# Rotary swap by matmul, triangular inverses later and inside the scan, and output weights loaded in one piece

### What is the reference?

```python
def rope_axis(x, ang):
    cos = jnp.cos(ang).astype(x.dtype)[:, None, None, :]
    sin = jnp.sin(ang).astype(x.dtype)[:, None, None, :]
    x1, x2 = jnp.split(x, 2, axis=-1)
    return jnp.concatenate([x1 * cos - x2 * sin, x2 * cos + x1 * sin], axis=-1)
...
# gdn_chunked: chunks of tokens, per direction

    kc, vc, gc, bc = chunks(k), chunks(v), chunks(g), chunks(beta)
    Gc = jnp.cumsum(gc, axis=-1)
    diff = Gc[..., :, None] - Gc[..., None, :]
    idx = jnp.arange(CHUNK)
    strict = idx[:, None] > idx[None, :]
    dec_strict = jnp.where(strict, jnp.exp(jnp.where(strict, diff, 0.0)), 0.0)
    a_mat = jnp.eye(CHUNK, dtype=f32) + bc[..., None] * jnp.einsum('nbhid,nbhjd->nbhij', kc, kc) * dec_strict
    rhs = jnp.concatenate([(bc * jnp.exp(Gc))[..., None] * kc, bc[..., None] * vc], axis=-1)
    sol = lax.linalg.triangular_solve(a_mat, rhs, left_side=True, lower=True, unit_diagonal=True)
    w, ub = sol[..., :dk], sol[..., dk:]
    kd = kc * jnp.exp(Gc[..., -1:] - Gc)[..., None]
    g_last = jnp.exp(Gc[..., -1])[..., None, None]
...
        def step(s, xs):
            w_n, ub_n, kd_n, gl_n, qd_n, aqk_n = xs
            u = ub_n - jnp.einsum('bhcd,bhde->bhce', w_n, s)
            o = jnp.einsum('bhcd,bhde->bhce', qd_n, s) + jnp.einsum('bhij,bhje->bhie', aqk_n, u)
            return gl_n * s + jnp.einsum('bhcd,bhce->bhde', kd_n, u), o

        s_fin, o = lax.scan(step, s0, (w, ub, kd, g_last, qd, aqk))
...
# the layer's mixing
    q_l = rope_2d(q.reshape(B, L, DA_HEADS, 2, DA_D), ang_row, ang_col)
    k_l = rope_2d(k.reshape(B, L, DA_HEADS, 2, DA_D), ang_row, ang_col)
...
    o_gdn = gdn_output(o_gdn_l, gate, gdn_norm_g)
    x_new = x + gt1 * (jnp.concatenate([o_da, o_gdn], axis=-1) @ w_out)
```

### What was edited?

Three things are done together. In the attention projection the partner channels come from a product with a constant signed permutation matrix on TensorE, into PSUM, in place of VectorE's shuffle; the sign moves from the sine table to the matrix. In the delta-rule stage VectorE starts group 0's inverse only after all units are built, and does the first 15 columns of group 1 ahead of the scan and the other 15 within its steps 0 and 1; group 2's transposed copy moves to the end of step 5, and its DMAs are issued together after step 6's rows. The output weights are loaded in one DMA in the gating stage, where TensorE no longer multiplies the first half of the contraction for the first two token tiles; these products are made in the output projection.

```diff
@@ -52,10 +52,14 @@
     t = np.arange(L)
     pos = np.where(axis[:, None] == 0, t[None, :] // 64, t[None, :] % 64)
     ang = pos.astype(np.float32) * inv.astype(np.float32)[:, None]
+    swap = np.zeros((P, P), np.float32)
+    for m in range(P):
+        first = (m % 32) < 16
+        swap[m + 16 if first else m - 16, m] = -1.0 if first else 1.0
+    parts["swap"] = swap
     parts["eps"] = np.full((P, 1), EPS, np.float32)
     parts["causal"] = np.where(col <= row, 0, big)
-    sign = np.where((d % 32) < 16, -1.0, 1.0)
-    rope = {"cos": np.cos(ang), "sin": sign[:, None] * np.sin(ang)}
+    rope = {"cos": np.cos(ang), "sin": np.sin(ang)}
     names, at, arrays = {}, 0, []
     for name, a in parts.items():
         names[name] = (at, a.shape[1])
@@ -282,7 +286,6 @@
     rope = A.take("rope", 2, L)
     raw = A.take("raw", 3, 512)
     tmp = A.take("rope_tmp", 2, 512)
-    partner = [(p + 16) % 32 for p in range(32)]
     w_in = e.in_["w_in"][0].rearrange("(k p) n -> p k n", p=P)
     NC = 8
     wm, acc, row = A.take("w_rows", 2, KD, 512), A.take("row_acc", 2, 512), A.take("row_out", 2, 512)
@@ -301,7 +304,7 @@
     first = {c: min(i for i, t in enumerate(tasks) if t[1] == c) for c in range(3)}
     last_of = {c: max(i for i, t in enumerate(tasks) if t[1] == c) for c in range(3)}
     roped = [i for i, t in enumerate(tasks) if t[0] in "qk" and t[3] >= LC]
-    s_rope, s_mm, s_raw, s_done, s_own = (e.sem(f"dap_{n}") for n in ("rope", "mm", "raw", "done", "own"))
+    s_rope, s_mm, s_raw, s_swap, s_done, s_own = (e.sem(f"dap_{n}") for n in ("rope", "mm", "raw", "swap", "done", "own"))
     with nc.Block() as block:
         @block.sync
         def _(sp):
@@ -326,6 +329,12 @@
 
         @block.tensor
         def _(pe):
+            def swap(r):
+                pe.wait_ge(s_raw, roped[r] + 1)
+                if r >= 2:
+                    pe.wait_ge(s_done, r - 1)
+                nc.tensor.matmul(e.ps[:, 4 + r % 2, :], e.const("swap"), raw[:, r % 3], start=True, stop=True).then_inc(s_swap, 1)
+
             def row_sum(c):
                 pe.wait_ge(s_acc, c + 1)
                 if c >= 2:
@@ -347,6 +356,7 @@
                                                start=(k == 0), stop=(k == KD - 1))
                 ins.then_inc(s_mm, 1)
                 while done < len(roped) and roped[done] < i:
+                    swap(done)
                     if done % 2 and done >= 3:
                         row_sum(done // 2 - 1)
                     done += 1
@@ -407,11 +417,10 @@
                 o = s - LC
                 dst = e.qT[:, m, o:o + n] if kind == "q" else e.kT[:, m, s:s + n]
                 dve.wait_ge(s_raw, i + 1)
-                nc.vector.stream_shuffle(tmp[:, 1], raw[:, r % 3], partner).then_inc(s_own, 1)
                 nc.vector.tensor_tensor(tmp[:, 0], raw[:, r % 3], rope[:, 0, o:o + n], ALU.mult).then_inc(s_own, 1)
-                dve.wait_ge(s_own, 3 * r + 2)
-                nc.vector.tensor_tensor(tmp[:, 1], tmp[:, 1], rope[:, 1, o:o + n], ALU.mult).then_inc(s_own, 1)
-                dve.wait_ge(s_own, 3 * r + 3)
+                dve.wait_ge(s_swap, r + 1)
+                nc.vector.tensor_tensor(tmp[:, 1], e.ps[:, 4 + r % 2, :], rope[:, 1, o:o + n], ALU.mult).then_inc(s_own, 1)
+                dve.wait_ge(s_own, 2 * r + 2)
                 nc.vector.tensor_tensor(dst, tmp[:, 0], tmp[:, 1], ALU.add).then_inc(s_done, 1)
                 row_part(r)
                 if r % 2 and r >= 3:
@@ -941,9 +950,6 @@
     P6 = A.take("f_p6", GH, 64)
     Gs, Ts, Bi, Kd, Eg, _ = (e.g_small[:, i] for i in range(6))
     groups = ((0, 4), (4, 8), (8, TA))
-    e.w_o = A.tensor[:, A.words - KD * D:A.words].rearrange("p (k n) -> p k n", n=D)
-    e.s_wo = e.keep_sem("or_wo")
-    FIRST = 14
     rows_d = e.rows_d
     e.gate_dram = nc.dram_tensor("gate_scratch", (GH, P, L), F32).ap()
     blk_d, inv_d, invt_d = (nc.dram_tensor(f"gd_{n}", (3, P, 1024), F32).ap() for n in ("blk", "inv", "invt"))
@@ -1022,14 +1028,12 @@
                 sp.wait_ge(blk_st[g], 128)
                 sp.dma_start(BK[g % 2][0:n], blk_d[g, 0:n].rearrange("u (r c) -> u r c", c=32)).then_inc(blk_ld[g], 16)
 
-            def inverses_out(g):
-                n = 8 * GH * (groups[g][1] - groups[g][0])
+            def inverses(g):
+                lo, hi = groups[g]
+                n = 8 * GH * (hi - lo)
                 sp.wait_ge(passed, g + 1)
                 sp.dma_start(inv_d[g, 0:n].rearrange("u (r c) -> u r c", c=32), BK[g % 2][0:n]).then_inc(inv_st[g], 16)
                 sp.dma_start(invt_d[g, 0:n].rearrange("u (r c) -> u r c", c=32), BT[0:n]).then_inc(inv_st[g], 16)
-
-            def inverses_in(g):
-                lo, hi = groups[g]
                 sp.wait_ge(inv_st[g], 32)
                 for d in range(2):
                     straight, turn = (inv_d, invt_d) if d == 0 else (invt_d, inv_d)
@@ -1054,8 +1058,7 @@
                 for d in range(2):
                     aqk_rows(s, d)
             sp.wait_ge(zeroed, 1)
-            inverses_out(0)
-            inverses_in(0)
+            inverses(0)
             sp.wait_ge(gate_mm, 8)
             for s in range(TC):
                 for d in range(2):
@@ -1065,20 +1068,13 @@
                 for d in range(2):
                     eg_rows(s, d)
             sp.wait_ge(zeroed, 2)
-            inverses_out(1)
-            inverses_in(1)
+            inverses(1)
             for s in range(4, TA):
-                if s == 7:
-                    inverses_out(2)
                 for d in range(2):
                     eg_rows(s, d)
                     aqk_rows(s, d)
-                if s == 7:
-                    inverses_in(2)
-                if s == 8:
-                    for i in range(2):
-                        sp.wait_ge(gate_st[i], 16 * GH)
-                    sp.dma_start(e.w_o[:, 0:4], e.in_["w_out"][0].rearrange("(k p) n -> p k n", p=P)[:, 0:4]).then_inc(e.s_wo, 16)
+                if s == 6:
+                    inverses(2)
 
         @block.gpsimd
         def _(pool):
@@ -1397,32 +1393,26 @@
                                                op0=ALU.mult, op1=ALU.mult).then_inc(nb, 1)
                 if (n + 1) % 8 == 0:
                     turn(n // 8)
-                if n == FIRST:
-                    inverse_begin(0)
-                if n >= FIRST:
-                    inverse_columns(0, 2 * (n - FIRST), 2 * (n - FIRST) + 2)
-            inverse_columns(0, 2 * (2 * TA - FIRST), 18)
             turn(2)
-            inverse_columns(0, 18, 30)
+            inverse_begin(0)
+            inverse_columns(0, 0, 30)
             inverse_end(0)
             inverse_begin(1)
-            inverse_columns(1, 0, 10)
             dve.wait_ge(gate_mm, 2 * GH)
             for d in range(2):
                 nc.vector.memset(S[:, d, 0], 0.0).then_inc(state[d], 1)
+            inverse_columns(1, 0, 8)
             for d in range(2):
                 key_product(0, d)
-            inverse_columns(1, 10, 30)
-            inverse_end(1)
+            inverse_columns(1, 8, 15)
             for s in range(TA):
                 lat = s >= TC
                 for d in range(2):
                     c = chunk[d][s]
                     dve.wait_ge(r_mm[d], s + 1)
                     TT(KT[:, eg_slot(s, d)], e.gvt[:, c].rearrange("p (h n) -> p h n", h=GH), bank(d), ALU.subtract).then_inc(r_in[d], 1)
-                if s == 5:
-                    dve.wait_ge(third, 61)
-                    inverse_end(2)
+                if s < 2:
+                    inverse_columns(1, 15 + 8 * s, 19 + 8 * s)
                 for d in range(2):
                     dve.wait_ge(k_mm[d], s + 1)
                     dve.wait_ge(gs[d], s + 1)
@@ -1441,6 +1431,13 @@
                         dve.wait_ge(adec[d], s + 1 - TC + 1)
                         dve.wait_ge(kq_mm[d], s + 1 - TC + 1)
                         TT(v, v, bank(2 + d), ALU.mult).then_inc(aqk[d], 1)
+                if s < 2:
+                    inverse_columns(1, 19 + 8 * s, min(23 + 8 * s, 30))
+                if s == 1:
+                    inverse_end(1)
+                elif s == 5:
+                    dve.wait_ge(third, 61)
+                    inverse_end(2)
     A.give("f_rows", "f_bk0", "f_bk1", "f_bt", "f_tb", "f_tmp", "f_ptmp", "f_xta", "f_xtb", "f_go", "f_eg", "f_kt", "f_kd", "f_u", "f_state", "f_gs", "f_p5", "f_p6",
            "g_small", "gqT", "gkT", "gvt")
 
@@ -1454,8 +1451,7 @@
     gn = A.take("gdn_norm", 1)
     e.rows, e.g2 = A.take("rows", 4, D), A.take("norm2", D)
     e.w_r, e.s_wr = A.take("w_r", KD, NE), e.keep_sem("or_wr")
-    A.take("w_o", KD, D, high=True)
-    assert A.used["w_o"][1] == A.words
+    e.w_o, e.s_wo = A.take("w_o", KD, D, high=True), e.keep_sem("or_wo")
     e.s_rows2, e.s_g2 = e.keep_sem("go_rows"), e.keep_sem("go_g2")
     sq = A.take("gsq", 2, GH * GD)
     ss = A.take("gss", TL, GH)
@@ -1468,7 +1464,7 @@
```

(28 more changed lines are left out.)

### Where does the old version spend its time?

One profiled execution on the slowest core, in us unless ns is written; L12 is line 12 of the kernel. 1 busy time (PEld: TensorE's weight loads), 2 busy tenths in 40 slices (PEclk: granted clock), 3 DMA queues, 4 the chain that ended last, 5 costly groups with the idle time before them and its releaser, 6 DMA issues. The chain is left out here.

```text
span 3681.8 us, 32940 instructions
## 1 busy us (share of the span) xinstructions
PE 3437.5 (93%) x12628; PEld 1788.6 (49%) x12628; DVE 1530.7 (42%) x2841; ACT 748.2 (20%) x1454; POOL 560.1 (15%) x437
## 2 busy tenths in 40 slices
PE   6999999987996799999978999899999999999999
PEld 3446655546943344444434664355444444444444
DVE  3727853665445100000008568999223312221510
ACT  2005632433521000000002223233301101001000
POOL 0003420025700000000000020144200222221000
PEclk8999999988997899999998999999999999999999
DMA  6400000034344688888843032122223011110400
GB/s 243 166 10 24 1 13 23 24 103 111 92 149 177 243 316 321 316 315 317 318 148 146 0 68 89 55 66 69 103 69 109 29 46 46 46 42 22 154 23 35
DMA packets 199730, 427.52 MB, mean 116 GB/s; under 512 B 71465, under 2 KB 125897, under 8 KB 186769
## 3 DMA queue, kind: packets, MB, share of 16 engines
q1 hardware_dynamic: 190162, 394.11, 30.9%
q0 software_dynamic: 8272, 29.38, 2.6%
q10 hardware_dynamic: 1152, 2.10, 0.2%
HBM read 380.50 MB, written 43.88 MB: 115 GB/s over the span
## 5 line engine op out<-in xcount | busy, mean ns | idle before, releaser
L1863 PE MATMUL psum<-arena 128*128 128x512 f32 x1536 | 669.0, 593 | 2.7 <-DVE arena L1946 1.3
L3276 PE MATMUL psum<-arena 128*128 128x512 f32 x1232 | 533.8, 596 | 4.3 <-DVE arena L3334 3.4
L1863 PEld LDWEIGHTS psum<-arena 128*128 128x128 f32 x1536 | 288.8, 190 | 360.2 <-issue 357.1
L3276 PEld LDWEIGHTS psum<-arena 128*128 128x128 f32 x1232 | 235.5, 191 | 302.2 <-issue 296.7
L3430 PE MATMUL psum<-arena 128*128 128x512 f32 x528 | 226.9, 592 | 3.6 <-PEq L3249 3.6
L741 PE MATMUL psum<-arena 128*128 128x512 f32 (+1 forms) x512 | 198.3, 540 | 1.1 <-PEq L451 1.1
L2901 PE MATMUL psum<-arena 128*128 128x512 f32 x416 | 191.1, 602 | 3.7 <-ACT arena L2963 3.3
L2407 DVE TENSOR_SCALAR_CACHE_REDUCE arena<-arena 128x1024 f32<-128x1024 f32 (+2 forms) x192 | 173.6, 942 | 2.6 <-PEq L2480 0.8
L3430 PEld LDWEIGHTS psum<-arena 128*128 128x128 f32 x528 | 99.7, 189 | 130.9 <-issue 130.6
L2990 POOL TENSOR_SCALAR arena<-arena 128x128 f32<-128x128 f32 (+7 forms) x64 | 112.9, 1776 | 327.9 <-DVE arena L3026 327.9
L2151 PE MATMUL psum<-arena 128*128 128x512 f32 (+1 forms) x384 | 161.2, 580 | 0.0
(11 more groups left out here) (515 smaller groups left out, 4629.6 us busy)
## 6 DMA issues: line engine op xcount, KB each, us to landing
arena<-in_w_gate_dram SPq DMA_DIRECT2D x32, 2048.0 KB, 7.5
arena<-in_w_up_dram SPq DMA_DIRECT2D x32, 2048.0 KB, 9.1
arena<-in_w_down_dram SPq DMA_DIRECT2D x32, 2048.0 KB, 8.2
arena<-in_w_mod_dram SPq DMA_DIRECT2D x12, 2048.0 KB, 9.5
arena<-gd_rows SPq DMA_DIRECT2D x56, 256.0 KB, 3.9
arena<-in_w_in_dram SPq DMA_DIRECT2D x22, 512.0 KB, 4.7
arena<-in_w_ffn_gate_dram SPq DMA_DIRECT2D x11, 1024.0 KB, 5.3
arena<-in_w_ffn_up_dram SPq DMA_DIRECT2D x11, 1024.0 KB, 5.3
```

Source lines behind the costliest of these rows:

```text
L1863: ins = nc.tensor.matmul(ps[:, banks + j, :], lhs[:, k], W[n][:, h, k % 4, j * 512:(j + 1) * 512], start=(k == 0), stop=(k == KD - 1))
L3276: ins = nc.tensor.matmul(out(q), left[:, k], right[:, k], start=first and k == 0, stop=last and k == 3, skip_group_check=not first)
```

### How long did it take before?

| | us |
|---|---|
| median of 3 runs | 3686.19 |
| lowest, highest | 3683.62, 3686.19 |
| profiled execution, its own time | 3683.62 |
| its span | 3681.8 |
| TensorE busy in the span | 3437.5 (93%) |
| VectorE busy | 1530.7 (42%) |
| ScalarE busy | 748.2 (20%) |
| GpSimd busy | 560.1 (15%) |

### What happened to the run time?

The kernel now needs 1.3% more time.

| | before | after |
|---|---|---|
| median, us | 3686.19 (4 runs) | 3732.94 (4 runs) |
| lowest, highest | 3683.62, 3693.80 | 3731.02, 3739.34 |
| span of the profiled execution | 3681.8 | 3729.1 |
| mean granted clock | 0.966 | 0.963 |

The change makes the kernel slower by 46.75 us; the ratio is 1.0127, 95% interval [1.0107, 1.0146]. The two spans differ by 47.3 us. Cut at records of the same line in each kernel, they differ as follows; each number is a difference of two start times in the timelines (of a start and the span's end in the last row). The two profiled executions took 3683.62 and 3731.01 us.

The account below looks back on a forecast made before the run. The prediction took the bound to differ by stage, with TensorE always busy in the attention projection. It summed 13.8 us (swap), 10 us (output projection) and 5 us (delta-rule stage) to 29 us over 3686.2: 3715 us, range 3705 to 3726.

Parts of the forecast that it names:

- the third term: Delta-rule stage: scan starts some 1.5 us earlier, VectorE gains about 10 us in steps 0 and 1, GpSimd's pace absorbs part: +5 us.
- The swap's price: Attention projection, TensorE always busy: 16 added swap products at 0.865 us cost 13.8 us, all on the path.
- The output projection's price: Output projection: 16 moved products add 13.8 us, less the filled 3.35 us wait and transposes ending about 1 us earlier: +10 us.
- The way to no loss: Delta-rule stage: inverse steps fit VectorE's waits, earlier scan returns 10 us or more, swaps fall into waits: about 3685 us; faster 0.02.

### Why was the prediction wrong in size and right in direction?

It forecast 3715 us, +29, with a range of 3705 to 3726. The change took 3732.94 us, +46.75, so it lies above the range. The forecast was a sum of three terms: 13.8 us for the swap products, 10 us for the output projection, 5 us for the delta-rule stage. The traces show +13.9, +9.5 and +20.1 us, and +3.8 us elsewhere. The change lost most of its time in four places: 15.9 us in one scan step, by the way back of group 2's inverses; 13.9 us by the swap products; 9.5 us by the output products; and 4.5 us by the moved columns of groups 0 and 1.

**The largest loss, and the main cause of what the forecast missed, is group 2's way back.** The changed kernel copies group 2's inverses at the end of scan step 5 and then issues two stores, waits for them, and issues 16 loads, all in SyncE's queue ahead of the load of the rows that GpSimd needs for step 7. These rows went out at 994.12 us, 21.6 us later than at the place they had in the kernel before (7.6 us behind VectorE's subtraction in step 5); GpSimd waited 20.8 us for them, and the step from 6 to 7 took 30.4 instead of 14.5 us. Done alone in the kernel before, this one edit took 12.3 us more, ratio 1.0031 [1.0017, 1.0046], and 13.9 us in that step. With the rows put ahead of the 16 loads in the changed kernel the step fell to 19.45 us.

**The step of the prediction that failed** is the third term, "GpSimd's own columns set the pace of steps 2 to 4 and absorb part: +5 us". It priced what VectorE does in steps 0 and 1 and gave group 2 no price at all. What the queue would have shown: before, these rows went out at 953.83 us, ahead of the loads at 956.45, and GpSimd used them 5.3 us later. Most of these 5.3 us is the transfer: in the changed kernel GpSimd, which was waiting, began 3.75 us after the rows' issue. So there was little slack, and most of the 16 loads take 0.45 us to issue, behind a wait of some 4.5 us for the stores. An instruction's place in an in-order queue had to be followed to the user of what stands behind it.

**The other parts of the third term held in kind, not in size.** Group 0 was to end about 6 us later and ended 4.8 us later. The scan's start was to come 1.5 us earlier and came 5.8 us earlier. VectorE's operations were to slow down beside GpSimd and add about 10 us; they went from 0.38 to 1.32 us (128x210 elements) and steps 0 and 1 grew by 14.2 us. GpSimd's pace was to absorb part, and steps 2 to 5 gave back 3.9 us. The three make +4.5 us, close to the 5 us of the term, and that is luck: errors of 4 us each way cancelled. With only these columns moved the kernel took 6.8 us more, ratio 1.0023 [1.0013, 1.0032]. The Trainium skill, SBUF — State Buffer, section "Who interferes with whom", says that a VectorE instruction with two SBUF inputs contends with a GpSimd instruction that reads SBUF, and that one with at most one SBUF input, outside the two-port performance modes, does not. The traces agree: the inverse's operations, with both inputs in SBUF, went from 0.38 to 1.32 us, while the subtraction that reads PSUM took 0.69 us beside a GpSimd product of 1.27 us (at 961.60 us before) and 0.69 us with GpSimd idle (at 1039.58 us after).

**The swap's price was right.** 16 products at 0.865 us, on an engine that was 100% busy, were to cost 13.8 us, and the attention projection grew by 13.9 us in the change and by 13.7 us with the swap alone. VectorE's dropped shuffle bought nothing. With the swap alone the kernel took 16.9 us more, ratio 1.0047 [1.0030, 1.0063]: the surplus stands in later stages, in its trace among others as 2.8 us in the output projection, where the granted clock was 0.80 instead of 0.93 on average in the first 25 us.

**The output projection's price was right.** +10 us were forecast, 13.8 us of products less a filled wait of 3.35 us, and the trace shows 9.5 us; with this part alone the kernel took 8.9 us more, ratio 1.0019 [1.0008, 1.0030]. The 16 early products, which ran while VectorE prepared the rows, had been nearly free: without them the stage that gates the scan's output is only 0.7 us shorter, and in their place TensorE idles 11.23 us.

**The way to no loss** was to be that the inverse work fits into VectorE's waits and the scan starts earlier. The scan did start 5.8 us earlier, and lost more than that in its first two steps. With all of group 1 ahead of the scan and group 0 late, the kernel took 2.5 us more than before, ratio 1.0009 [0.9999, 1.0019]: where these columns stand hardly matters (1.5 us between the two timelines), as their cost is paid either ahead of the scan or in it. The swaps did not fall into waits either; TensorE had none there.

**What stays open.** The delta-rule stage lost 20.1 us up to the scan's last step, where the two edits to it alone lost 13.7 us (group 2's way back) and 2.7 us (the columns of groups 0 and 1) up to the same place; where the other 3.7 us come from when both are in was not traced further. Behind the output projection, in stages that the change does not touch, the traces differ by 3.5 us, 2519.1 against 2515.6 us, with a granted clock of 0.97 instead of 1.00 in a window of 120 us. The traces of the six other changed kernels have 2521.1 to 2528.3 us there, and the traced execution of the kernel before was the fastest of its four, which differ by 10.2 us; so these 3.5 us show no effect of the change. For the same reason it stays open why the medians of two parts lie above what their own stages lost (6.8 against 2.7 us for the columns, 16.9 against 13.8 us for the swap). The four parts alone add up to 1.20% against 1.27%, within the uncertainty.

### What carries over to other kernels?

An in-order DMA queue is a path of its own: when a store, its wait and its loads are moved, look at what is queued behind them, who uses it, and how much slack it had; here a delay of 21.6 us made the step 15.9 us longer, so less than 6 us were absorbed. Price added products by the stage: where TensorE is always busy they cost their full time, and where it waits for another engine they were nearly free here (16 products for 0.7 us), so work taken from such a gap comes back at full price. Work of VectorE with two SBUF operands, laid beside GpSimd's products on 128 partitions, took 1.3 in place of 0.4 us an operation here: such a place is not an empty wait, and it pays only if what is saved elsewhere is more.

### What did the runs show of the hardware that was not expected?

- VectorE and GpSimd fall into one beat when both read two SBUF operands: VectorE's operation goes from 0.38 to 1.32 us, GpSimd's from 1.27 to 1.40 us. Beside GpSimd's short operations on 64 partitions most of the same kind of VectorE operation took only 0.54 to 0.65 us.
- What TensorE's clock costs after a wait differs between traced executions of the same code: behind a wait of 3.35 us in the output projection the kernel before went on at a granted clock of 1.00 (2.4 GHz), and behind one of 3.36 us the kernel with the swap alone at 0.50 (1.2 GHz), which made the stage 2.8 us longer. With one trace of each kernel it is not shown whether the kernel or the execution decides.
